# Softmax sums by ScalarE logarithm and exponential, the first values of a block one beat later, eight result buffers in the experts

### Which function is being tuned?

```python
for i in range(DEPTH):                       # DEPTH = 2
    h = rmsnorm(x, g_mix[i])
    x = x + token_mixer(h, ...)              # A: grouped-query attention, B: latent attention,
                                             # C: two-way gated linear attention; gated merge; w_out
    h = rmsnorm(x, g_ffn[i])
    x = x + (swiglu(h, ...) if i % 2 == 0 else moe_ffn(h, ...))
return rmsnorm(x, g_final)

# inside A and B, for each block of queries:
p = softmax(q @ k.T * scale)                 # the sums of exp are divided out at the end here
y = p @ v
# moe_ffn: for each expert e
out = out + gate[..., e:e+1] * swiglu(h, w_e_gate[e], w_e_up[e], w_e_down[e])
```

### What was edited?

In the mixers, the values of the first beat of a block move one beat back, so that the second beat issues two. VectorE only copies `num`. ScalarE takes the logarithm of the sums straight from PSUM, and after two blocks the exponential of its negative, 128x512 at once; the four reciprocals and the copy to `den` are gone. The bank is free when `acc` and the new `lnd` are both there.

```diff
 def pe_mixers(pe, K, l):
-        if t:
+        if t >= 2 and t % 8 == 2:
+            pe_values(pe, K, l, t - 2)
+        if t and t % 8 != 1:
             pe_values(pe, K, l, t - 1)
 def pe_values(pe, K, l, t):
         pe.wait_ge(s["acc"], l * 64 + n)
+        if l * 64 + n:
+            pe.wait_ge(s["lnd"], l * 64 + n)
 def act_mixers(act, K, l):
         act.activation(out=K.PT[t % 3][:], ..., func=AF.Exp, scale=scale).then_inc(s["exp"], 1)
+        act_sums(act, K, l, t)
+def act_sums(act, K, l, t):
+    s = K.s
+    n, beat = divmod(t - 8, 8)
+    if n < 0:
+        return
+    odd = n % 2
+    if beat == 0:
+        if odd == 0 and n:
+            act.wait_ge(s["y"], l * 32 + n // 2)
+        act.wait_ge(s["av"], l * BEATS + 8 * n + 8)
+        out, src = K.den[odd * 64:odd * 64 + 64, :], K.ps[4][64 - odd * 64:128 - odd * 64, :]
+        act.activation(out=out, in_=src, func=AF.Ln).then_inc(s["lnd"], 1)
+    elif beat == 1 and odd:
+        act.wait_ge(s["lnd"], l * 64 + n + 1)
+        act.activation(out=K.den[:], in_=K.den[:], func=AF.Exp, scale=-1.0).then_inc(s["rc"], 1)
 def dve_mixers(dve, K, l):
-            dve.reciprocal(out=K.den[:, part], in_=K.den[:, part]).then_inc(s["rc"], 1)
 def dve_sums(dve, K, l, n):
-    dve.tensor_copy(out=K.den[vr, :], in_=K.ps[4][sr, :])
     dve.tensor_copy(out=K.num[vr, :], in_=K.ps[4][vr, :]).then_inc(s["acc"], 1)
```

```diff
 def pool_mixer_loads(pool, K, l, t, st, b):
+    if t == beat_of(NSTEP - 1, 2):
+        pool.wait_ge(s["c_sp"], (l + 1) * NSTEP)
+        pool.wait_ge(s["c_x"], (l + 1) * p.n_x)
+        for n in range(3):
+            pool_merge_piece(pool, K, l, n)
 def pe_expert(pe, K, ex, m, h, split):
             if ex:
-                pe.wait_ge(s["e_evd"], 6 * ex)
+                pe.wait_ge(s["e_evd"], 6 * ex - 1)
                 pe.wait_ge(s["e_eva"], 4 * ex)
+        elif ch == 1 and ex:
+            pe.wait_ge(s["e_evd"], 6 * ex)
             elif half == 1 and q == 0:
-                pe.wait_ge(s["e_evd"], 6 * ex + 3)
-                pe.wait_ge(s["e_eva"], 4 * ex + 2)
+                pe.wait_ge(s["e_evd"], 6 * ex + 1)
+                pe.wait_ge(s["e_eva"], 4 * ex + 1)
 # the evictions, on VectorE and ScalarE alike
-                if k >= 4:
-                    dve.wait_ge(s[f"yst{k % 4}"], 16 * (k // 4))
+                if k >= 8:
+                    dve.wait_ge(s[f"yst{k % 8}"], 16 * (k // 8))
```

More of the change, by code:

```diff
@@ L321, in route_add @@
 def route_add(K, tt):
-    return (f"x{tt}", 176) if tt < 3 else (XQ[tt - 3][0], XQ[tt - 3][1] + 16)
+    return (f"x{tt}", 144) if tt < 3 else (XQ[tt - 3][0], XQ[tt - 3][1] + 16)
 class Chain:
@@ L358, in tt_ @@
     return slice(tt * 128, tt * 128 + 128)
-SEMS = """turn exp av xa xd acc rc y
+SEMS = """turn exp av xa xd acc lnd rc y
  c_sp c_cum c_tr c_sc c_x c_kv c_in c_e1 c_ln c_eb c_enb c_xa c_xd c_qt c_kt c_eg c_kd c_ms c_u c_o c_kdT c_sq o_ln o_add o_ex c_y
@@ L369 @@
  wB1 wCg wqkv wgc wup0 wup1 wB2 wAkv wAq rope tabB qs0 qs1 qs2 wm0 wm1 wm2 wo wf0 wf1 wf2 wd rtc mts
- wgu0 wgu1 wgu2 wdn0 wdn1 wdn2 wdn3 wdn4 mtab0 mtab1 xs0 xs1 xs2 xs3 xs4 yst0 yst1 yst2 yst3 yt0 yt1 yt2 yt3 yo v_mt v_dma""".split()
-XQ = (("x3", 160), ("x4", 32), ("x5", 32), ("x6", 32), ("x7", 32), ("tabB", 32), ("rope", 640), ("xw0", 128), ("xw1", 128), ("xw2", 128), ("xw3", 128),
+ wgu0 wgu1 wgu2 wdn0 wdn1 wdn2 wdn3 wdn4 mtab0 mtab1 xs0 xs1 xs2 xs3 xs4 yst0 yst1 yst2 yst3 yst4 yst5 yst6 yst7 yt0 yt1 yt2 yt3 yo v_mt v_dma""".split()
+XQ = (("x3", 128), ("x4", 64), ("x5", 64), ("x6", 64), ("x7", 64), ("tabB", 32), ("rope", 640), ("xw0", 128), ("xw1", 128), ("xw2", 128), ("xw3", 128),
       ("qs0", 384), ("qs1", 320))
 H3 = (("qs2", 320), ("const", 80), ("mt0", 16))
-TAIL = (("x4", 48), ("x5", 48), ("x6", 48), ("x7", 48), ("xw0", 144), ("xw1", 144), ("xw2", 144), ("xw3", 144), ("tabB", 48), ("rope", 656),
+TAIL = (("x4", 80), ("x5", 80), ("x6", 80), ("x7", 80), ("xw0", 144), ("xw1", 144), ("xw2", 144), ("xw3", 144), ("tabB", 48), ("rope", 656),
         ("qs0", 400), ("qs1", 336), ("qs2", 416), ("const", 160), ("mt0", 96), ("rtc", 32), ("yt0", 0), ("yt1", 0), ("yt2", 0), ("yt3", 0))
@@ L519, in lay_out @@
     K.o_hb = [o(f"o_hb{i}", [128, D], BF16) for i in range(2)]
+    K.o_xr += [o(f"o_xr{i}", [128, D]) for i in range(4, 8)]
     o = Room(nc, Y0)
@@ L571, in lay_out @@
     K.wdn += [o(f"wdn{i}", [128, 2048], BF16) for i in range(3, 5)]
+    K.yst += [o(f"yst{i}", [128, 512]) for i in range(4, 8)]
     WG = nc.sbuf_top // 64 * 64 - 8192
-    assert RT <= WG
+    assert max(o.at, RT) <= WG
     K.wgu.append(Room(nc, WG)("wgu2", [128, 4096], BF16))
@@ L1019, in pe_merge @@
             pe.wait_ge(s["acc"], (l + 1) * 64)
+            pe.wait_ge(s["lnd"], (l + 1) * 64)
             pe.wait_ge(s["y"], 32 * l + 16)
@@ L1400, in act_mixers @@
     s, p = K.s, K.p
-    for t in range(BEATS):
+    for t in range(BEATS + 2):
+        if t >= BEATS:
+            act_sums(act, K, l, t)
+            continue
         b = 2 * (p.turn[("qk", t)] % 2)
@@ L1491, in act_out @@
             act.wait_ge(K.s["r_add"], tt + 1)
-            act_norm(act, K, 48, tt, K.o_xr[tt % 4][:], K.o_sq[tt % 2])
+            act_norm(act, K, 48, tt, K.o_xr[tt % 8][:], K.o_sq[tt % 2])
         if tt:
@@ L1574, in act_experts @@
                 k = 10 * ex + 5 * half + i
-                if k >= 4:
-                    act.wait_ge(s[f"yst{k % 4}"], 16 * (k // 4))
+                if k >= 8:
+                    act.wait_ge(s[f"yst{k % 8}"], 16 * (k // 8))
                 gate = K.mtab[ex % 2][:, i, 2:3].bitcast(F32)
-                act.activation(out=K.yst[k % 4][:], in_=K.ps[(half * 5 + i) % 8], func=AF.Copy, scale=gate).then_inc(s["e_eva"], 1)
+                act.activation(out=K.yst[k % 8][:], in_=K.ps[(half * 5 + i) % 8], func=AF.Copy, scale=gate).then_inc(s["e_eva"], 1)
     for tt in range(NT):
@@ L1805, in dve_mixers @@
     s, p = K.s, K.p
-    for t in range(BEATS + 6):
+    for t in range(BEATS + 1):
         n, beat = divmod(t, 8)
@@ L1850, in dve_sums @@
     vr = slice(odd * 64, odd * 64 + 64)
-    sr = slice(64 - odd * 64, 128 - odd * 64)
     if odd == 0 and n:
@@ L1942, in dve_out @@
     for tt in range(NT):
-        dve.wait_ge(s[f"x{tt % 4}"], 32 + 16 * (tt // 4 + 1))
+        dve.wait_ge(s[f"x{tt % 8}"], 32 + 16 * (tt // 8 + 1))
         dve.wait_ge(s["o_mm"], tt + 1)
-        x = K.o_xr[tt % 4][:]
+        x = K.o_xr[tt % 8][:]
         dve_residual(dve, K, x, tt % 2 * 2, x)
@@ L1965, in dve_dense @@
             tt = 8 * hf + tl
-            dve.wait_ge(s[f"x{tt % 4}"], 96 + 16 * (tt // 4 + 1))
+            dve.wait_ge(s[f"x{tt % 4}"], 64 + 16 * (tt // 4 + 1))
             dve.wait_ge(s["o_mm"], 16 + tt + 1)
@@ L2134, in dve_experts @@
                 k = 10 * ex + 5 * half + i
-                if k >= 4:
-                    dve.wait_ge(s[f"yst{k % 4}"], 16 * (k // 4))
+                if k >= 8:
+                    dve.wait_ge(s[f"yst{k % 8}"], 16 * (k // 8))
                 gate = K.mtab[ex % 2][0:w, i, 2:3].bitcast(F32)
                 src = K.ps[(half * 5 + i) % 8][0:w, :]
-                dve.tensor_scalar(out=K.yst[k % 4][0:w, :], in0=src, scalar1=gate, scalar2=None, op0=ALU.mult).then_inc(s["e_evd"], 1)
+                dve.tensor_scalar(out=K.yst[k % 8][0:w, :], in0=src, scalar1=gate, scalar2=None, op0=ALU.mult).then_inc(s["e_evd"], 1)
             if half == 0 and ex == NEXP - 1:
@@ L2155, in dve_combine @@
     tt, half = divmod(k, 2)
-    dve.wait_ge(K.s[f"x{k % 4}"], 176 + 16 * (k // 4 + 1))
+    dve.wait_ge(K.s[f"x{k % 4}"], 144 + 16 * (k // 4 + 1))
     x = K.xres[:, tt, half * 512:half * 512 + 512]
@@ L2323, in pool_mixers @@
             K.pool_before = "c_y", l * 16 + 4 * h + i + 1
-        if t % 8 == 5 and t >= 16 and (t - 13) // 8 % 2:
-            m = (t - 13) // 16
+        if t % 8 == 3 and t >= 16 and (t - 11) // 8 % 2:
+            m = (t - 11) // 16
             if m < 16:
@@ L2329, in pool_mixers @@
                 out = K.yT[0][:, (m - 16) // 4, tb_(m % 4)]
-            pool.wait_ge(s["rc"], l * 128 + 4 * (m + 1))
+            pool.wait_ge(s["rc"], l * 32 + m + 1)
+            pool.wait_ge(s["acc"], l * 64 + 2 * m + 2)
             pool_turn(pool, K)
@@ L2335, in pool_mixers @@
             pool_mixer_loads(pool, K, l, t, st, b)
+        if t == BEATS - 12:
+            pool.wait_ge(s["a_fin"], (l + 1) * 20)
+            pool.dma_start(out=K.wo[:], in_=K.dr[f"wO{l}"]).then_inc(s["wo"], 16)
 def pool_mixer_loads(pool, K, l, t, st, b):
@@ L2486, in pool_results @@
         to = bass.IndirectOffsetOnAxis(ap=K.mtab[ex % 2][0:w, i, 1:2], axis=0)
-        pool.indirect_dma_start(out=K.dr[f"yt{half}"], out_offset=to, in_=K.yst[k % 4][0:w, :], in_offset=None).then_inc(s[f"yst{k % 4}"], 16)
+        pool.indirect_dma_start(out=K.dr[f"yt{half}"], out_offset=to, in_=K.yst[k % 8][0:w, :], in_offset=None).then_inc(s[f"yst{k % 8}"], 16)
 def pool_experts(pool, K):
@@ L2617, in sp_out @@
     if l == 0:
-        for tt in range(4):
```

(29 more changed lines are left out.)

### Where does the old version spend its time?

One profiled execution on the slowest core, in us unless ns is written; L12 is line 12 of the kernel. 1 busy time (PEld: TensorE's weight loads), 2 busy tenths in 40 slices (PEclk: granted clock), 3 DMA queues, 4 the chain that ended last, 5 costly groups with the idle time before them and its releaser, 6 DMA issues.

```text
span 4961.0 us, 75129 instructions; the slowest of 8 cores (4852.5 to 4961.0 us)
## 1 busy us (share of the span) xinstructions
PE 4225.0 (85%) x25657; PEld 2229.0 (45%) x25657; DVE 1939.9 (39%) x3688; ACT 1942.6 (39%) x2847; POOL 892.2 (18%) x953
## 2 busy tenths in 40 slices
PE   6888888879899998888788789859888898897895
PEld 3444433324444443444433234437647556374571
DVE  4666666732322124666666622331112111011133
ACT  4667577742321124767677732211101111010112
POOL 1121222223200000112222223231111111111201
PEclk8999999999999999999999999979999999998997
DMA  4000110022454331000110032418767677585876
GB/s 116 13 4 16 30 32 27 22 64 39 103 150 111 77 85 30 8 4 16 35 34 24 23 64 39 122 40 150 133 125 140 133 131 133 104 144 109 158 169 196
DMA packets 116340, 391.01 MB, mean 79 GB/s; under 512 B 19168, under 2 KB 30816, under 8 KB 97760
## 3 DMA queue, kind: packets, MB, share of 16 engines
q0 software_dynamic: 65008, 275.09, 30.9%
q1 hardware_dynamic: 50928, 110.52, 6.7%
HBM read 576.85 MB, written 49.61 MB: 126 GB/s over the span
## 4 chain that ended last, share of the span: by engine, by line
PE 70%; DVE 9%; issue 7%; DMA 6%; ACT 5%; POOL 1%; SPq 0%; DVEq 0%; ACTq 0%; POOLq 0%; another core or an unknown queue 0%
PE ps L1223 15%; PE ps L1244 11%; PE ps L1015 7%; PE ps L1081 6%; PE ps L821 4%; PE ps L1029 3%; PE ps L1101 3%; PE ps L822 3%; ACT PT L1407 2%; PE ps L897 2%; PE ps L796 2%; DMA yt<-yst,mtab 2%; PE ps L786 2%; DVE num L1856 1%; PE ps L787 1%
## 5 line engine op out<-in xcount | busy, mean ns | idle before, releaser
L1407 ACT ACTIVATE PT<-ps 128x1024 bf16<-128x1024 f32 x1024 | 1012.4, 1025 | 260.2 <-PE ps L787 141.6
L1223 PE MATMUL ps<-xgT,wgu 128*128 128x256 bf16 (+1 forms) x7168 | 852.0, 283 | 109.4 <-issue 55.2
L1223 PEld LDWEIGHTS ps<-xgT,wgu 128*128 128x128 bf16 x7168 | 710.8, 99 | 251.2 <-issue 113.5
L1244 PE MATMUL ps<-wdn,aT 128*128 128x512 bf16 (+1 forms) x2072 | 529.9, 392 | 82.4 <-DVE yst L2139 72.1
L1567 ACT ACTIVATE sgf<-ps 128x304 f32<-128x304 f32 x448 | 166.1, 421 | 778.1 <-PE ps L1223 743.7
L2120 DVE TENSOR_TENSOR aT<-ps,sgf 128x304 bf16<-128x304 f32 x448 | 192.1, 470 | 696.9 <-PE ps L1223 678.8
L1015 PE MATMUL ps<-hT,wm 128*128 128x512 bf16 x1536 | 366.2, 382 | 26.1 <-DMA wm<-wM 26.1
L1244 PEld LDWEIGHTS ps<-wdn,aT 128*128 128x128 bf16 (+1 forms) x2072 | 182.9, 99 | 417.1 <-issue 283.1
L1081 PE MATMUL ps<-hT,wf 128*128 128x512 bf16 x1408 | 307.1, 381 | 4.0 <-ACT hT L1320 4.0
L1485 ACT ACTIVATE sg<-ps,vec 128x512 bf16<-128x512 f32 x192 | 131.9, 687 | 360.0 <-PE ps L1015 360.0
L821 PE MATMUL ps<-PT,Va 128*128 128x512 bf16 x512 | 202.5, 395 | 65.5 <-DVE num L1856 56.8
(11 more groups left out here) (265 smaller groups left out, 6397.7 us busy)
## 6 DMA issues: line engine op xcount, KB each, us to landing
wgu<-wE POOLq DMA_DIRECT2D x112, 1024.0 KB
wdn<-wEd POOLq DMA_DIRECT2D x112, 512.0 KB, 6.2
wf<-wF POOLq DMA_DIRECT2D x22, 1024.0 KB, 7.9
ropeA<-ropeA SPq DMA_DIRECT2D x40, 512.0 KB, 3.9
wm<-wM POOLq DMA_DIRECT2D x48, 384.0 KB, 4.9
o_xr<-x SPq DMA_DIRECT2D x19, 512.0 KB, 5.0
x_in<-x SPq DMA_DIRECT2D x16, 512.0 KB, 16.5
x<-o_xr SPq DMA_DIRECT2D x16, 512.0 KB, 3.7
```

Source lines behind the costliest of these rows:

```text
L1223: ins = pe.matmul(ps[banks[2 * v + i]][:, 0:b - a], w[:, v, c, k, :], K.xgT[:, k, a:b], start=(k == 0), stop=(k == 7))
L1244: ins = pe.matmul(ps[(half * 5 + i) % 8][0:wd, :], K.aT[:, 4 * q + c, at:at + wd], w[:, c, :], start=(q == 0 and c == 0), stop=(q == 6 and ...
L1407: act.activation(out=K.PT[t % 3][:], in_=K.psall[:, b * 512:b * 512 + 1024], func=AF.Exp, scale=scale).then_inc(s["exp"], 1)
```

### How long did it take before?

| | before |
|---|---|
| time, median of 3 | 4948.46 us (4937.54 to 4950.21) |
| profiled execution | 4962.57 us, span 4961.0 us |
| busy over the span | PE 85%, DVE 39%, ACT 39%, POOL 18% |

### Faster or slower?

Faster: a run takes 2.5% less time than it did.

| | before | after |
|---|---|---|
| time, median | 4949.34 us of 4 | 4830.10 us of 3 |
| ratio, 95% interval | | 0.9752 [0.9712, 0.9792] |
| profiled execution, span | 4962.57, 4961.0 us | 4830.25, 4828.7 us |

The change saves 2.5%, about 119 us, half of the 240 us forecast; 4830 us lies outside the range of 4640 to 4800. Executions in which a die (four of the eight cores) ran at a lower clock are left out of every time and ratio, stage times are read on cores that it did not touch, and a ratio is given only where three executions or more are left.

What follows compares the result with a forecast made beforehand. TensorE, busy 85% of the span, was taken to set the pace nearly everywhere. Experts 125, mixers 82, merge weights 26 and residual ring 7 sum to 240 us saved, so 4708 us, range 4640 to 4800 us.

Steps and rivals of the forecast that it cites:

- Experts: Expert stage: of 157 us of TensorE waits at turns, 22 us stay and 135 us go; 10 us given back, 125 us net.
- late weights: Expert stage: transfers have less slack at a share of 0.70, so 10 us are given back in waits for weights.
- the first: Expert stage: eight buffers and narrower waits leave 1 to 2 us a turn, so 135 of 157 us go.
- Mixers: Both mixer layers: less waiting for copies and VectorE, minus what ScalarE's added work gives back, net 82 us.
- the largest term: Mixers: one beat of delay covers most of the 106.5 us the first value products wait for copies; 20 us stay.
- The two smaller terms of the mixers: Mixers: VectorE's lost work shortens TensorE's other waits for it by some 40 us; ScalarE's added work gives back 45 us.
- The logarithm in ScalarE's queue: Mixers: it sits between two softmax exponentials and waits for the last value product; 45 us given back.
- The path to 4965 us: Mixers: each logarithm delays exponentials and TensorE by its time plus 1.5 us, over 300 us for 128 blocks; slower, chance 0.03.
- Merge and output: Merge: the 26.1 us wait for its first weights goes; the wider residual ring gives perhaps 7 us.

### Why was the prediction right in direction and wrong in size?

The main cause of the gain lies in the experts: TensorE no longer waits for the fifth eviction of a half, the copy of its fifth bank of results out of PSUM. Before, that eviction stood until a result tile had been scattered to memory. Between the two halves of an expert's down products TensorE waited 72.1 us in eight gaps before and 11.8 us after, and the whole stage went from 1573.5 to 1485.7 us, 88 of the 132 us that the slowest core lost between the two profiles. Two edits aim at this wait: eight result tiles in place of four, and TensorE waiting only for the banks that it is about to write. With four tiles put back and the narrower waits kept, the kernel took 4842.2 us, ratio 0.9758 [0.9713, 0.9803], not to be told from the change's 0.9752, and TensorE again waited 11.8 us. The prediction credited tiles and waits together; the waits alone do it. The eight tiles alone were not run; with them the fifth eviction was done 2.2 us after the last product instead of 5.3 to 12.2 us, so they would probably have removed most of this wait too.

Experts: I forecast 135 us less waiting, less 10 us for late weights; the stage lost 88 us. The failed step is the first: I took all of TensorE's 85.0 us between experts for waits on evictions, because the view by tile lists them under the result tiles. Only 20 us of them went. The rest was there before, beside the evictions: TensorE picks one of three code paths for each expert (512, 560 or 608 rows), and jumps over the others, up to three times, at some 5 us each. On all eight cores the gaps are 1.9 us where no path is jumped over and 12.1 to 18.5 us with three jumps. With one path for all experts the gaps between them fell from 65.1 us in seven to 13.4 us in seven, on the slowest core. The trace of before had said it: of TensorE's idle time ahead of the experts' gate and up products (us in total, times, longest), 55.2 us were put down to "issue", no wait that the profile shows, and only 41.2 to the evictions.

```profile
PE ps L1223 <- issue: 55.2, 4, 16.6
PE ps L1223 <- DVE yst L2139: 41.2, 4, 13.0
```

In one gap of 17 us the instruction queue moved 0.08 MB in five packets. The Trainium skill, Runtime: NRT & Kernel Launch, section Instruction fetch mechanics, says that a taken branch whose target is not in the pages at hand waits for a fetch of the target page by DMA; the trace agrees, with gaps of 3 to 17 us that vanish with the branches. The 10 us for late weights did not come: waits for `wgu` were 13.1 us before and 12.4 after, with the DMA share at 0.77 in place of 0.72. In return the products themselves took 15 us less at a higher granted clock, which was not in the sum.

Mixers: I forecast 82 us for both layers, and measured 6. The failed step is the largest term: that one beat of delay for the first values of a block gains most of the 106.5 us of waiting for VectorE's copies, all but 20. The delay does take that wait away, but TensorE meets others in the beat that it emptied. It reaches the linear attention's products about 0.9 us sooner, and VectorE, which stands at the copy of the finished block, has not updated their state; it then stands at the next scores, whose banks wait for ScalarE's exponentials. Per block of core 5 the 0.90 us ahead of the values became 0.63 us ahead of the linear attention and 0.60 us ahead of the scores. With the delay but the sums left on VectorE, the mixers of a layer took 921 to 922 us, longer than the 913 to 915 of before; with the sums on ScalarE and no delay they took 893 to 895 us, and the kernel's two executions 4785.0 and 4820.3 us. So the move of the sums was worth some 20 us a layer, and the delay, which I counted as the gain, took 18 of them back. Moving VectorE's copy behind its other work cut the linear attention's wait to 0.37 us and raised the scores' to 0.87; taking the logarithm out of ScalarE's way did the reverse (0.76 and 0.24 us). How much of this is the ring of three exponential tiles, which the delayed values free later (41.6 us of ScalarE's waits against 4.1), stays open.

The two smaller terms of the mixers were near what the run without the delay shows, read on core 5 in layer 0. TensorE's wait for the copies fell there from 53.4 to 27.5 us. Its other waits for VectorE, relieved of reciprocals and of a copy, fell from 57.5 to 41.0 us, some 33 us for two layers where I had 40. Its waits for ScalarE rose from 28.7 to 52.6 us, some 48 us for two layers where I gave back 45. With the delay added, the waits for the copies are gone, but the other waits for VectorE are 67.6 us, more than before, and those for ScalarE 70.5. The logarithm in ScalarE's queue, where ScalarE is idle for 39.9 us a layer, is not what failed: with it moved away the mixers were only about 5 us shorter. The path to 4965 us, every logarithm holding up TensorE by its own time and a wait, did not come. (Its price was also summed too high: 128 logarithms at 0.69 and 1.5 us are 280 us, and pass 300 only with the 64 exponentials.)

Merge and output were right: the wait of 26.1 us for the first merge weights is gone, the merges themselves took 4 us less on top, and the output of the first layer, with the wider residual ring, 8 us less where 7 were forecast.

### What carries over to other kernels?

A wait that is shown on one semaphore can hide a second one that runs beside it: before counting a gap as gained, look what else had to happen in it, above all where part of it is listed as "issue" at a branch. Delaying an operation past its wait helps only if the engines that it waits for are not also needed for what comes up in its place. And ask of each wait which buffer it really guards; narrowing the wait can do the work of a larger ring, at no cost in memory.

### What did the runs show of the hardware?

A choice between code paths on TensorE costs microseconds: on the slowest core 3 to 17 us between two experts, sorted by how many paths were jumped over, against 1.9 to 2.0 us on all cores without branches and 1.9 us where the branches were there but no path was jumped over.

Closing TensorE's gaps gave back more than their length: with 73 us less idle time in the experts, the same 9520 recorded products took 1378.2 us in place of 1392.9, at a mean granted clock of 0.97 in place of 0.94. In the experts of the slowest core the granted clock stood at half, the lower of its two levels (1.2 GHz), for 184.5 us in 17 stretches before and for 100.0 us in 10 stretches after, each of which began while TensorE stood idle or just after; with one path for every expert it was 6.8 us, at a mean granted clock of 1.00.
